# Causal mask of a stick-breaking attention kernel: two 64-row masking parts in place of one 128-row identity matmul, with the instruction order written anew

## The chip, the cores and the metric

The kernel runs on the eight cores of one Trainium2 chip. Each core computes one element of the batch (4096 tokens of width 1024) with the same program and other data; nothing is exchanged between cores. The metric is the device time in microseconds of the slowest core. Engines in the rows: PE is TensorE's matmul, PEld its weight load, DVE is VectorE, ACT is ScalarE, POOL is GpSimd, SP is the queue that issues most transfers.

## The reference

One layer: RMSNorm of x, one input projection to 5632 columns, then two branches. The attention branch has 8 heads of 64; the other is a chunked gating branch. Both are multiplied by a SiLU gate, projected up to 1024, merged with sigmoid gates, projected once more and added to x; a last RMSNorm follows. What matters here is the attention:

```
z = q k^T / 8                      # one head, query t, key s
before = s < t                     # causal, the diagonal itself excluded
log_keep  = where(before, log_sigmoid(-z), 0)
log_stick = (sum of log_keep over the keys from s to the last) - log_keep[s]
w = where(before, exp(log_sigmoid(z) + log_stick), 0)
out = w v
```

A masked score of minus 30000 makes the kept share sigmoid(-z) equal to 1, so a masked key takes nothing from the stick and gets no weight.

## The kernel before

Queries are handled in 8 tiles of 512; heads in 4 pairs `p`. A pair of a query tile is a chain; there are 32 chains. Two heads of a pair lie in partitions 0 to 63 and 64 to 127 (`HP[0]`, `HP[1]`) of the keys `kT` and the queries `qb`. A unit `z` (`pe_z`, lines 777 to 793) computes the scores of 128 keys against 512 queries for both heads: two matmuls that contract over 64 rows each (L787), one in each half of the array, each into its own 512 columns of a score buffer of 1024 columns (two such buffers, `ZP`). The keys of a unit are every G-th key of a segment of 128 G keys, so consecutive units of a segment hold neighbouring keys. The segment of a chain that lies on the diagonal has G = 4, hence four diagonal units a chain and 128 of the 576 units in all. In a diagonal unit two more matmuls (L791) add the mask to the two heads' scores: identity (128 rows) times a window of 512 columns of the table `NEGM`, whose entry is -30000 where 4j >= column - 3.

After a unit ScalarE takes the sigmoid of the score buffer into a ring of 28 slots (`act_sig`, L1010) and VectorE multiplies along the units of a segment (L1353). At a segment's end ScalarE takes the logarithm (L1020), a carry unit `c` on TensorE (`pe_c`, L801) sums logs over later keys, ScalarE takes the exponential of it (L1026), VectorE scales four ring slots at a time with it (L1361), and TensorE multiplies these with differences of v into the output (`pe_o`, L819, 64 columns of the array for each head).

Segments are grouped in 43 batches. `ENT` sets the order of the attention's units: first up to 8 score units of a batch, then the carry units of the batch before, then the rest of the scores. All other work of TensorE stands in the stream of fills (`pe_fill`): the transposes (L664) and input projections (L681, L684) of all tokens, then, tile by tile, the other branch, the gates and the output projections (L713, L719, L726, L733, L749, L759). Each of these contracts over 128 rows, mostly with 512 columns, in halves of four matmuls.

The program order on each engine is written out by hand as text tables. `PE_ORDER` is a string of counts and letters: `44f2a4f` means 44 steps of the fill stream, 2 of the attention's units, 4 of the fill stream; `o` is a group of four outputs. `ACT_ORDER` (e empties a fill's PSUM bank, a attention, r rest), `DVE_ORDER` (e, r, p products, x scalings, y chain ends) and `SP_ORDER` (f, q, z, d, y: its transfers) do the same for the other queues. `follow` plays a table. Each of these engines works strictly in its table's order, and semaphores set when a step may start.

The constants `cst` (128 x 1156) come by one transfer and are converted to bf16 by one VectorE copy (`dve_setup`); the tables of the mask are columns of it.

Of the kernel before, what the change touches and what calls it, by code (L numbers as in the profile page):

```python
# [15 lines left out]
NEG = -30000.0  # L16
# [18 lines left out]
PE_ORDER = unpacked(
    "44f2a4f2a18f2a8f2a8f2a3f2a4f2a12f2a4f2a4f2a4f2a5f2a8f2a2faoa4f2a3fo2a3fo2a4fo2a4f2a4f2a4f2a5f2a8f2a"
    "2faoa4fo2a4f2o2a3f2a4f2a4f2a2f2a2f2a4f3aoao2ao2f2a3fo2a3f2a2f2a2f2a7f2a2f2a4f2o2a3fo2a3f2a3f2a3f2a4f"
    "4ao3f2af2o2a4f2a2f2a2f2a7f2a2f2a4f2o2a3fo2a3f2a3f2a2f2a3f2a4f4aoaoa2fo2a4f2a3f2af2a2f2a5f2a6f2a2f2a"
    "4f2o2a3f2o2a3f2a3f2a2f2a3f2a3f2a5f2a4fo2a2fo2aof2afof2a3f2a3f2af2a2fa2fa4f2a3f2a3f2o2aoao7a3f2a3f2af"
    "2a4f3o2a3fo2a3f2a3f2a4f4aofo2a3fo2a2f2a2f2a4f3a3f2o2a3f2a3f2afafa5f2a3f2a4fo2a3f2o4a2f2a6f2a2fao2a2f"  # L40
    "ao2a2f2a2fa4f2a2f2a2f2o2a2fo2a2f2a2f2a5f2afa3fo2a3fo2a3f2a3f2a5f4aof2o2a3f2a2f2a2f2a4f3a3f2o2a3f2a3f"
    "2afaf2afa5f2a3f2a4fo2a3f2o5afa3f2a4f2a2fao2a2fao2ao2a2f2a2fa4f2a2f2ao2ao4fo2a4f6a5f2afa6f2o2ao12f2a"
    "3f2a3f2a3f2a3f4ao5f2o2a3f2afafa3f2a3f2a5fa3f2a2foafa4f2o2a3f2a2f2a4f2a2f2a2f2a2o2f2a2fof2afafa3f2a2f"
    "2a3fa2f2ao5f2o2a3f2a3f2a3f2a3f2a3f2a4f4ao3fofo2a3f2a3f2a3f2a2f2a3f2a5fa3f2a4fo2a3f2o2aoafa3f2a3f2a3f"
    "2a2f2a2f2a2o2f2a2fo2a2f4a4f2a2f2a4f3a3fo2f2ao2ao2ao4a13f2a5f4ao5fo2fo3f2a3f2a3f2a3f2a2f2a3f2a5fa3f2a"
    "4fo2a3f2o2aoafa3f2a3f2a3f2a2f2a2f2a2o2f2a2fo2a2f2a2fafafafafa2fa2f2afa3f2a4fo5f2o2afo2f2a3f2a3f2a3f"
    "2a3f2a3f2a4f4ao3fof2o2a3f2a3f2afafa3f2a3f2a4f2a5fa2f2a6f3o2aoa2f2a2f2a4f2a3fa2f2afafa3f4a2of2a3f2o4a"
    "3f2a2f2a7f2a4f2a5fa2f2a3f2o2a3f2o2a3f2a3f2a3f2a3f2a3f2a4f2a2f2a4f2o2a3fo2a3fo2a2f2a4f2a3f2a4f2a5f2a"
    "2fao2f2a2f2o2ao2a2f3a2fa2f2a2f4a3f2ao7f2o2a5fo2a3f2a6fa4f4o32f")
ACT_ORDER = unpacked(  # L50
    "2re2re2r3er2er6erere2ae2aer4ere2a4er2a2e2aer2ae2aer2e2a2er2a2e2a2eaearae3ar4ae2ae4aer2a2e2a2er2a2e2a"
    "2eaearae3ar4ae2ae4aere2a2e2ae2ar2a2r8ar2a3e4ae2ae4aer8aere2ae2a2e2ar2a2r4ar2a3e5aeae4aer8aere2ae2ae"
    "2are2ae2ae6a2e5ae3ae5ae5ae2ae4a2e2ae2ae4ae3ae3aea2ea3er2ar3ae3ae3re2a3r2a3ea2raraer2e3ae2a4re2a2e18a"
    "2e2ae2ae2ae6ae4aer4ae4ae2ae2ae8ar2ar2ar2a2e4a2r2e3a3eara2ra2e3a2r3e2a2ea2raer3a2e2a3r2ae2a3er2ae2ae"
    "6ae2ae2ae2ae6aer4ae2ae6a2e2ae2ae10ar2ar2ar2a2e4a2r2a3e3a2eara2ra2e5a2r3e2a2ea2raer3ae2are4a2r3e2ar2e"
    "10ae2ar4e2ae2ae8aer2a2e6ar5a2r3a2eara3e2r2a2e2ae2r2ae4r4aer2a2e3r2aea2e2aear2e2aerarae6a2e4a2e4ae2ar"
    "6a2e2ae2ae2ae2ae7a2r3ar2a2e3ara2er2a2r2ae3r4ae2a2e2r2a2e2re2ar4aer2e2area2eaer4aer12a4e6aer2a3e2ae2a"
    "e2ae7a2r3ar2a2e3ara2er2a2r2ae3r4ae2a2e2r2a2e2re2ar2area2e2area2earaeae5ar2a2e2a2e4a2e4ar2ar6a2e2ae2a"
    "e6ar2ar2ar3a2ear2er2aera2e2a2e2r2a3e2r2a2e2r2ar2a2r2e2are5a2ere4a2e8a2e2are4a2e2ae2ae2ae2ae4ar2ar6ar"
    "2ar4ar2a2eara2reaera2e2r2a3e2r3a2erar2erara3e7aear2e2a2r2are8a3e2a2e2a2e2ae2a4e4r")  # L60
DVE_ORDER = unpacked(
    "6re3rer4e5re2r7er2e7r2e3p3e2rererp3ereprep2eperpr2e2p3e2r2pe2rp2e2p3eperpr2ep2erxeryx2e2xey2pepy2rpy"
    "2pe2rp2e2p3eperpr2ep2erxerxexyexepey2pr3p2ep2rpep3rp2xrxyr2expepepy3pepepepr3erpexexexpr3py2pepe2rpe"
    "p3rprxr2e2xp2ey3pe3pepepr3erpexexexprprpy3p2eprer2pepe2p2x2ex3pepyp2e2pepe3p2epepepe2x2e2xpepepy3pe"
    "2p2epe2p2epepepxrxr2xerpepy3r2pep3r4p7rperp4rp4rpre4rp2r2e2r2xr2x3rpy2rp2rp2rprp3epe3rpr2pepe2pr4xpe"
    "peprpy2p2er3p2er2xpx3p2eper3p2er2x2py2p2erp2epre2pep2erxe2re2xp2r3p2r2e3p3rprx3rpxp3ryp4rep3repr2prp"
    "3rp4re4r2xrxp3rp3rep2rp2rp2rp2rpr3epe4rexepxr2p2epyr3p2er2p2e3xpepr3pepeprpe2xeprpy2pep3ep2rpe3pep2e"
    "rxe2re2xp2r3p2rp2e4p3rprx3rp2xp3ryp4rep3repr2prp3rp4rprp3r2x2erxp2rpe3rp2rp2rp2rp2rpr2p4ep4rexep2xre"
    "p2eyprp2er2er3p2er2pe2p2er3x2pep3ep2r2peperperpep2e3rxr2e2xp2rpy2r3pe4rpep3rprp7rprp3r2xerx4rperprp"
    "3rp2rp2rep3rpe2rp2rp3rp3e3rexrxepxepryp2epr2p2epr2pep2epr2pe3xpepr2p2er4p2ereper2p2ep2e2rerxer3xpr2e"  # L70
    "yp2r2perp2re2p4rp3r5pr2xe3rxp3reprprp3rp4rpreprp3rp5rep2rp2rep5rx3e3xp2reryprpe2pe2pr4p2er2er2p2e3xe"
    "prp2er2p2er4p2ereper2p2ep2e2rerxer3xpr2eyp2r2perp2re2p4rp3r5pr2xe3rx3rperprp3rp4rperprp3rp5rep2rp2rp"
    "2rpe2rprper3e3rx2ep3xrp2epyrpepepr2p2eprpepep2epr2pe4xpepr2p2erp2eprpepepe2rpeprereprprp2erxr3x2r2py"
    "4rp3r2prep3rp3r2eprprp3rp4rpre4rp2rp3rp3r2xer2xp2rp2rpr2p3epre2rpr2p2eprp2erp2epeprxexe2xprepypepr4p"
    "2erpe2p2ep3ep2rpepexerxer2xpereprpr2pr2epr2pep3rp4rp3rpre6rprp3rxre2r3x2rpeyrprp3rp2rp2r2eprp2re2p2r"
    "p2rp2rpr3px3e2rer3xpr7p4xy2er3er2er2er2er2er2erer3e2r2ere3r2e2r")
# [10 lines left out]
def build_nc(S):  # L87
# [62 lines left out]
    ident = cstb[:, 0:128]  # L150
# [194 lines left out]
    HP = (slice(0, 64), slice(64, 128))  # L345
# [422 lines left out]
    def pe_slot(e, r):  # L768
        if r >= 2:
            kind, x = ENT[r - 2]  # L770
            if kind == "z":
                e.wait_ge(a_sig, x + 1)
            else:
                e.wait_ge(a_x, x + 1)
        return ZP[r % 2]

    def pe_z(e, k):
        s, i = UNITS[k]
        ch, base, G, k0, b, r0, _ = SBS[s]
# [744 lines left out]
```

## Time and profile before

| | us |
|---|---|
| median of 3 runs (lowest, highest) | 1636.43 (1635.35, 1637.06) |
| profiled execution, its own time | 1637.29 |
| span of its slowest core (core 7) | 1635.7 |
| PE busy in that span | 1418.8 (87%) |
| DVE busy | 1200.3 (73%) |
| ACT busy | 1143.2 (70%) |

The span runs from the first to the last instruction of the slowest core. Busy times of matmuls overlap, since a matmul's end is modelled and the next one starts before it; what a matmul costs is read from start to start.

### The profile page before, as it was taken

What the parts mean: (1) busy time and instruction counts of PE and PEld (TensorE: products, weight loads), DVE (VectorE), ACT (ScalarE), POOL (GpSimd) and SP (SyncE); (2) the same over time, 40 slices, a digit from 0 to 9 for tenths busy, and PEclk for the clock granted to TensorE, in tenths of its full rate; (3) what the DMA queues carried; (4) which work ended last, traced back from release to release, by engine and by line L of the source; (5) the groups of instructions that cost most, each with busy time, mean ns of one, the idle gap of its engine ahead of it and who ended that gap; (6) DMA issues with size and microseconds to landing.
All of it is one profiled execution on the core that took longest, in us unless ns stands there. A gap on an engine that the chain in (4) does not pass through costs nothing.

```text
span 1635.7 us, 26473 instructions; the slowest of 8 cores (1622.3 to 1635.7 us)
## 1 busy us (share of the span) xinstructions
PE 1418.8 (87%) x7287; PEld 564.4 (35%) x7287; DVE 1200.3 (73%) x1676; ACT 1143.2 (70%) x1420; POOL 157.9 (10%) x164
## 2 busy tenths in 40 slices
PE   2659998989899889889989888998998899899787
PEld 1324343334333333333333333333333333333233
DVE  2324566767669967886797698789779879878965
ACT  2224777878779777976895687688579668768951
POOL 2101111011001001100110010011011001101101
PEclk9779999989999999999999999999999999899998
DMA  9697776556634225333534334443354344336332
GB/s 189 183 151 140 160 160 135 122 102 139 131 100 171 85 97 196 135 96 109 198 120 124 137 133 162 148 181 104 108 204 155 107 153 152 117 125 226 142 135 91
DMA packets 123806, 229.87 MB, mean 141 GB/s; under 512 B 49808, under 2 KB 88080, under 8 KB 116496
## 3 DMA queue, kind: packets, MB, share of 16 engines
q1 hardware_dynamic: 80448, 195.66, 36.8%
q0 software_dynamic: 43216, 32.51, 12.4%
q8 instruction: 65, 1.06, 0.3%
q14 instruction: 77, 0.63, 0.1%
HBM read 202.05 MB, written 53.35 MB: 156 GB/s over the span
## 4 chain that ended last, share of the span: by engine, by line
PE 60%; ACT 12%; DVE 9%; issue 9%; DMA 8%; POOL 1%; DVEq 0%; ACTq 0%; SPq 0%; POOLq 0%
PE ps L726 11%; PE ps L681 8%; PE lp L787 8%; PE ps L819 7%; PE ps L759 6%; PE ps L749 5%; DVE ring L1361 4%; ACT ring L1010 4%; PE ps L719 4%; PE lp L791 3%; PE ps L684 3%; PE ps L713 2%; ACT L L1020 2%; DMA U<-x 2%; PE lp L801 2%
## 5 line engine op out<-in xcount | busy, mean ns | idle before, releaser
L1010 ACT ACTIVATE ring<-lp 128x1024 f16<-128x1024 f32 x576 | 563.4, 1028 | 191.1 <-PE lp L787 149.2
L1353 DVE TENSOR_TENSOR ring<-ring 128x1024 f16<-128x1024 f16 x500 | 341.9, 686 | 111.6 <-ACT ring L1010 104.2
L1361 DVE TENSOR_TENSOR ring<-ring,X 128x4096 f16<-128x4096 f16 x144 | 324.3, 2285 | 49.8 <-ACT X L1026 49.7
L726 PE MATMUL ps<-U 128*128 128x512 bf16 x1024 | 249.0, 390 | 7.1 <-DVE U L1095 4.0
L787 PE MATMUL lp<-q,kT 64*128 64x512 bf16 x1152 | 214.8, 414 | 30.3 <-ACT ring L1010 17.9
L681 PE MATMUL ps<-U 128*128 128x512 bf16 x768 | 183.4, 390 | 19.7 <-ACT kT L858 17.4
L819 PE MATMUL ps<-ring,dvb 128*64 128x512 f16 x1152 | 152.9, 396 | 32.1 <-DVE ring L1361 31.6
L726 PEld LDWEIGHTS ps<-U 128*128 128x128 bf16 x1024 | 96.5, 100 | 145.8 <-issue 48.1
L749 PE MATMUL ps<-U 128*128 128x512 bf16 x512 | 129.7, 395 | 8.9 <-DVE U L1276 4.7
L787 PEld LDWEIGHTS lp<-q,kT 64*128 64x128 bf16 x1152 | 68.1, 138 | 197.3 <-issue 195.7
L719 PE MATMUL ps<-U 128*128 128x512 bf16 x512 | 124.2, 388 | 4.9 <-ACT U L882 4.2
L759 PE MATMUL ps<-U 128*128 128x512 bf16 x512 | 120.0, 382 | 4.8 <-DMA U<-w_s 4.4
L681 PEld LDWEIGHTS ps<-U 128*128 128x128 bf16 x768 | 74.1, 100 | 115.1 <-issue 38.7
L801 PE MATMUL lp<-L,cstb 128*128 128x512 f16 x272 | 78.3, 412 | 38.2 <-ACT L L1020 37.6
L1246 DVE TENSOR_TENSOR U<-ps,U 128x512 f16<-128x512 f32 x116 | 77.5, 685 | 38.4 <-PE ps L749 33.7
L1438 POOL TENSOR_TENSOR st<-st,nh 128x1 f32<-128x1 f32 x32 | 27.9, 873 | 776.0 <-DVE st L1334 775.8
L819 PEld LDWEIGHTS ps<-ring,dvb 128*64 128x64 f16 x1152 | 60.0, 111 | 115.3 <-issue 83.4
L896 ACT ACTIVATE U<-ps 128x512 f16<-128x512 f32 x99 | 58.6, 601 | 58.3 <-PE ps L726 54.3
L1026 ACT ACTIVATE X<-lp 128x1024 f16<-128x1024 f32 x76 | 76.0, 1016 | 16.4 <-PE lp L801 15.9
L1020 ACT ACTIVATE L<-ring,tiny 128x1024 f16<-128x1024 f16 x76 | 84.4, 1142 | 1.3 <-DVE ring L1353 0.7
L791 PE MATMUL lp<-cstb 128*128 128x512 bf16 x256 | 78.9, 390 | 0.0
L1434 POOL TENSOR_TENSOR st<-st,nh 128x16 f32<-128x16 f32 x16 | 51.1, 3194 | 246.5 <-DVE st L1303 246.5
(102 smaller groups left out, 1501.6 us busy)
## 6 DMA issues: line engine op xcount, KB each, us to landing
U<-w_s SPq DMA_DIRECT2D x64, 768.0 KB, 4.8
U<-w_s SPq DMA_DIRECT2D x42, 1024.0 KB, 6.2
U<-x SPq DMA_DIRECT2D x60, 512.0 KB, 6.3
out<-U POOLq DMA_DIRECT2D x32, 512.0 KB, 3.5
hT_s<-U SPq DMA_DIRECT2D x8, 1024.0 KB, 8.0
U<-hT_s SPq DMA_DIRECT2D x8, 1024.0 KB, 8.1
dvb<-dv_s SPq DMA_DIRECT2D x20, 256.0 KB, 3.6
dvb<-dv_s SPq DMA_DIRECT2D x36, 128.0 KB, 3.5
```

Of the source, the lines that this page charges most:

```text
L681: ins = e.matmul(ps, lhsT=W1[:, c, col:col + 128], rhs=hT1[t % 2][:, c, :], start=(c == 0), stop=(c == 7))
L719: ins = e.matmul(ps, lhsT=w[:, c, m * 128:(m + 1) * 128], rhs=hT3[:, c, :], start=(c == 0), stop=(c == 7))
L726: ins = e.matmul(ps, lhsT=w[:, o + c * 128:o + (c + 1) * 128], rhs=hT3[:, c, :], start=(c == 0), stop=(c == 7))
L749: ins = e.matmul(ps, lhsT=w[:, o + c * 128:o + (c + 1) * 128], rhs=(ya3 if kind == "pa" else gs3)[:, c, :], start=(c == 0), stop=(c == 3))
L759: ins = e.matmul(ps, lhsT=mT3[:, c, b * 128:(b + 1) * 128], rhs=w[:, c, :], start=(c == 0), stop=(c == 7))
L787: ins = e.matmul(ps[:, hh * 512:(hh + 1) * 512], lhsT=kT[HP[hh], p, base + i:base + 128 * G:G], rhs=qb[ch % 4][HP[hh], :], start=True, sto ...
L791: ins = e.matmul(ps[:, hh * 512:(hh + 1) * 512], lhsT=ident, rhs=NEGM[:, 3 - i:515 - i], start=False, stop=True)
L819: ins = e.matmul(OB[HP[hh], :], lhsT=dvb[b % 2][:, r0 + i, hh * 64:(hh + 1) * 64], rhs=ring[:, k % NRING, hh * 512:(hh + 1) * 512], start= ...
L1010: e.activation(out=ring[:, k % NRING, :], in_=ZP[TICK["z", k] % 2], func=AF.Sigmoid, scale=-0.125).then_inc(a_sig, 1)
L1020: e.activation(out=Lb[s % 3], in_=ring[:, kl % NRING, :], func=AF.Ln, bias=tiny).then_inc(a_ln, 1)
L1353: e.tensor_tensor(out=ring[:, k % NRING, :], in0=ring[:, (k - 1) % NRING, :], in1=ring[:, k % NRING, :], op=ALU.mult).then_inc(v_pr, 1)
L1361: e.tensor_tensor(out=ring[:, k:k + 4, :], in0=ring[:, k:k + 4, :], in1=Xb[s % 4].unsqueeze(1).to_broadcast([128, 4, 1024]), op=ALU.mult). ...
```

## The change

The 128-row mask matmuls of a diagonal unit are replaced by matmuls over 64 rows. The 512 query columns are cut at column 253 + i (i is the unit's number in its segment, 0 to 3). For each part and each head one matmul contracts over the head's own 64 partitions: the part `UPPER` adds the mask to columns 0 up to the cut, for all 128 keys (keys 64 to 127 are all masked there, so they all take row 63 of the steps), and the part `LOWER` to the columns from the cut on, for keys 64 to 127 alone. The steps table `STAIRS` has 260 columns and stands twice, in partitions 0 to 63 and in 64 to 127. So a diagonal unit has 6 matmuls instead of 4; the weights of each new one are 64 x 128 and its columns some 256. The constants keep their 1156 columns. The four order tables are other strings of the same lengths in steps (1861 for PE, 1269 for ACT, 1676 for DVE, 468 for SP) with the same count of each letter; only the interleaving of the streams differs.

```
-    NEGM = cstb[:, 640:1155]
+    STAIRS = cstb[:, 640:900]
+    UPPER, LOWER = cstb[:, 900:1028], cstb[:, 1028:1156]
...
         if diag:
-            for hh in range(2):
-                ins = e.matmul(ps[:, hh * 512:(hh + 1) * 512], lhsT=ident, rhs=NEGM[:, 3 - i:515 - i],
-                               start=False, stop=True)
+            cut = 253 + i
+            for part, lo, hi, o in ((UPPER, 0, cut, 3 - i), (LOWER, cut, 512, 0)):
+                for hh in range(2):
+                    ins = e.matmul(ps[:, hh * 512 + lo:hh * 512 + hi], lhsT=part[HP[hh], :],
+                                   rhs=STAIRS[HP[hh], o:o + hi - lo], start=False, stop=(hi == 512))
...
-    cc = np.arange(515)[None, :]
-    c[:, 640:1155] = np.where(4 * j >= cc - 3, NEG, 0.0)
+    cc = np.arange(260)[None, :]
+    c[:, 640:900] = np.where(4 * (j % 64) >= cc - 3, NEG, 0.0)
+    c[:, 900:1028] = np.where((j % 64 == s) | ((j % 64 == 63) & (s > 63)), 1.0, 0.0)
+    c[:, 1028:1156] = np.where(j % 64 == s - 64, 1.0, 0.0)
```

In the tables, read out step by step with the lists of the code, the next step on TensorE after a diagonal unit is:

| step after a diagonal unit | before | after |
|---|---|---|
| another score unit (64 rows) | 63 | 69 |
| anything else (128 rows) | 65 | 59 |

## Rows read from the trace of the kernel before

**Rows 1.** The page: span, busy time by engine, granted clock in 40 slices.
```profile
span 1635.7 us, 26473 instructions; the slowest of 8 cores (1622.3 to 1635.7 us)
PE 1418.8 (87%) x7287; PEld 564.4 (35%) x7287; DVE 1200.3 (73%) x1676; ACT 1143.2 (70%) x1420; POOL 157.9 (10%) x164
PEclk9779999989999999999999999999999999899998
```

**Rows 2.** Stages: busy time of each engine, granted clock, DMA share, GB/s.
```profile
0.00:165.00 165.00, 100.10 (x490) 44.73 (x491) 50.39 (x79) 50.28 (x74) 26.92 (x38) 0.87 0.89 167
165.00:1560.00 1395.00, 1259.94 (x6513) 494.91 (x6512) 1104.52 (x1541) 1071.30 (x1316) 126.40 (x118) 0.96 0.46 138
1560.00:1636.00 76.00, 58.77 (x288) 24.71 (x286) 45.34 (x57) 21.56 (x30) 4.53 (x8) 0.93 0.34 122
```

**Rows 3.** The same stages, PE and PEld for the mask line L791 alone.
```profile
0.00:165.00 165.00, 9.32 (x28) 1.63 (x28) 0.87 0.89 167
165.00:1560.00 1395.00, 69.57 (x228) 13.00 (x228) 0.96 0.46 138
```

**Rows 4.** The chain of waits, shares by line, of 165 to 1560 and of 0 to 165.
```profile
by line: PE ps L726 11.5%; issue 9.2%; PE lp L787 8.6%; PE ps L819 8.2%; PE ps L681 7.5%; PE ps L759 6.7%; PE ps L749 5.5%; ACT ring L1010 4.8%; DVE ring L1361 4.4%; PE ps L719 4.3%; PE lp L791 3.5%; PE ps L713 2.8%; PE ps L684 2.7%; ACT L 
...
by line: DMA U<-x 19.8%; DMA U<-w_in 15.2%; PE ps L681 14.8%; DMA dv_s<-U 7.4%; DMA ring<-msk 6.0%; DMA ring<-x 5.3%; issue 4.8%; DMA za_s<-U 4.3%; PE ps L684 2.9%; PE lp L791 2.6%; POOL U L1417 2.4%; PE ps L664 2.0%; PE lp L787 1.6%; POOL 
```

**Rows 5.** PE's timeline, 1123 to 1128: two diagonal units, then fills.
```profile
1123.95 0.41 PE L787 MATMUL lp<-q,kT 64*128 64x512 bf16 x2
1124.29 0.61 PE L791 MATMUL lp<-cstb 128*128 128x512 bf16 x2
1124.83 0.41 PE L787 MATMUL lp<-q,kT 64*128 64x512 bf16 x2
1125.17 0.61 PE L791 MATMUL lp<-cstb 128*128 128x512 bf16 x2
1125.62 1.89 PE L726 MATMUL ps<-U 128*128 128x512 bf16 x8
1127.44 0.44 PE L787 MATMUL lp<-q,kT 64*128 64x512 bf16 x2
```

**Rows 6.** PE's timeline: two score units in a row, G = 4, then G = 12.
```profile
187.03 0.62 PE L787 MATMUL lp<-q,kT 64*128 64x512 bf16 x4
187.58 0.39 PE L691 MATMUL ps<-U,cstb 128*128 128x512 bf16 x1
...
385.46 0.66 PE L787 MATMUL lp<-q,kT 64*128 64x512 bf16 x4
386.05 1.04 PE L681 MATMUL ps<-U 128*128 128x512 bf16 x4
```

**Rows 7.** PE's timeline: matmuls of 128 columns, whole array (L664).
```profile
386.92 0.61 PE L664 MATMUL ps<-cstb,U 128*128 128x128 bf16 x8
387.37 1.89 PE L681 MATMUL ps<-U 128*128 128x512 bf16 x8
```

**Rows 8.** PEld's timeline at 1423: the two loads of a score unit.
```profile
1423.25 0.11 PEld L787 LDWEIGHTS lp<-q,kT 64*128 64x128 bf16 x2 [0.84 <-issue]
```

**Rows 9.** Waits of PE, then of ACT, 165 to 1560: total us, times, longest.
```profile
PE lp L801 <- ACT L L1020: 37.6, 23, 4.9
PE ps L819 <- DVE ring L1361: 29.4, 32, 2.1
PE lp L787 <- ACT ring L1010: 17.9, 29, 1.4
PE lp L787 <- ACT X L1026: 10.8, 20, 1.0
...
ACT ring L1010 <- PE lp L791: 39.9, 43, 3.8
```

More of the change, by code:

```diff
@@ L35 @@
 PE_ORDER = unpacked(
[L36 to L49, printed above, removed]
-ACT_ORDER = unpacked(
[L51 to L60, printed above, removed]
@@ L61 @@
-DVE_ORDER = unpacked(
[L62 to L76, printed above, removed]
@@ new lines @@
+    "44f2a2f2a20f2a7f2a9f2a3f2a2f2a14f2a4f2a4f2a4f2a5f2a8f2a2fa2fo2fa2fo2a4fo2a2fo2a3f2a3f2a4f2a4f2a5f2a"
+    "8f2a2fa2foa2f2ao3fo2aof2a6f2a3f2a3f2a3f2a9fafa4fafafoafa3fo2a2fo2a3fo2a3f2a4f2a4f2a3f2a5f2o2a3fo2a3f"
+    "2a3f2a2f2a8f2a2f2a4f2o2a3fo2a3f2a3f2a2f2a5f4a2o2a3fo2a3f2a2f2a3f2a2fafa5f2a2f2a4f2o2a3fo2a3f2a3f2a2f"
+    "2a2f2a3f2a6f2a2f2afo2f2ao2f2a3f2o2a3fafa2f2a5f2a5f2a5f2a2f2a4f2o2ao3ao6afa2fafa2f2a2f2a5f2o2a3f2o2a"
+    "3f2a3f2a2f2a2f2a6f2a2f2afo2fo2a3fo2a3fo2a2f2a5f2a3f2a5fo2a3fo2aof3afa6fa2f2afoa2fa2fo2a5f2af2a3fafa"
@@ new lines @@
+    "2f2a2o2f2a2fo6a3fa2f2a3fo2a3f2a3fo2a3f2a6f4aofo2a3fo2a2f2a2f2a4f3a3f2o2a3f2a3f2afafa4f2a3f2a4fo2a3fo"
+    "2a2fo3afa6fa2f2afoa2fa2fo2a5f2af3a2fa4f4a2o2a2fo2a2f3a2fafa2fa2fa2f2a3fo2a3f2a3f2o2a3f2a3f2a5f4ao2fo"
+    "2a3fo2a3f2a2f2a2f2a4faf2a3fo2a3fo2a3fo2a3f2a3f2af2a2f2a4f3o2a4f2a3f2a6f2a3fafaf2a2fao3fo2af2ao5a2fa"
+    "3f2a2f2a5f2o2a3fo2a3f2a2f2a2f2a5fa2f2a3f2o2a3fo2a3f2a3f2a3f2afafa4f2a3f2a4fo2a3fo2a2fo4af2a4f2a6faf"
+    "2ao2fo2a3fo2a3fo4a3f2afa3fa3f4ao3f2ao2f4ao2af2a2f2a4f3a2fo2a3f2o2aof2a3f2a3f2a3f2a3f4ao3fo2a3fo2a3f"
@@ new lines @@
+    "2a3f2a2f2a2f2a5fa2f2a5fo2a3f2o2afo2a5f2a4f2a3f2a4f2a2f2a2of2a3fo2a2f2a4f2a2f5afa4fa5fo2a3f2o2a3fo2a"
+    "3f2a3f2a3f2a3f2a3f2a4f4ao4fo2a3f2o2a3f2a2f2a3f2a3f2a4f2a5f3a6f2o2a3f2o2a3f2a3f2a4f2a3f2a2f2a5faf3a2o"
+    "ao3ao2a3fafaf2a7f2a4f2a5fa2f2a3f2o2a3fo2a3fo2a3f2a3f2a3f2a3f2a3fafa3fo2a4fo2a3f2o2a3f2af2a4f2a4f2a6f"
+    "2a6f2a2fao3fo2a3fo2a2fo9afa5f2a2f2a2fo2ao2a5f2o3f2a6fa4f4o32f")
+ACT_ORDER = unpacked(
+    "2re2re2r5er2er5er2aere2a4er2e2ar4e2aere4are2a4e2aere2aere2a2eae2ae3ar2aer2ae4aer2ae2a2e2aer2a2e2a2ea"
+    "earae3ar2ae2ae7aereae2a2e3ar2a2r3e3aer4a2e2ar8aeraeae4a2e3arae2reae3are2ae3aer7aer2a2e2ae2ar2ae6a3e"
+    "4ae2ae5ae5ae4ae2ae4ae2ae2ae2ae4ae4a2e2a2e2a2e2ra2e3a3rare2ra3e3raea2erae3ae2a2re2re2ae18aeae3a2e4a2e"
+    "4ae6ar2e4a2e8ar3arar4a2e3a2r2e2a3ea3ra2ea2r3e2a2ea2rear3a2er3ae2ar2ere2ae2are10ae2ae2ae2ae6aer4ae2ae"
+    "6a2e2ae2ae8ar3arar4a2e3a2r2e2a3ea3ra2ea2r3e2a2ea2rear3aere5ar2a3e2r4ae2ae8ae2ar2ae2ae2ae2ae6a2e4are"
+    "4ae2ae6ar4ar2ar6a2e2a2r2eaear2eae2r3a3rereae2rea2rea2e4aea2erer2ar2ae13aeae2ae2ae2ae3ar3a2e2ae2ae2ae"
+    "2ae8ar3arar4a2e4a2ra2e2a2r2aera4r3e2a2e2r2ae2ar2aer2e3aer2eaear5aer12ae4ae2ae2ae4ae2ar2ae6ae2ae2ae2a"
+    "e2ae7ar2arar4a2ear2eara2rae3r2a2r3e4aer2aere2r2ae2a2e2aer2eaeare3ar7a2e4a2e4a2e4arar7a2e2ae2ae6ar3ar"
+    "ar3a2e2a2r2eaer2e2a2r2e2a2r3e2a2e2r2ar2a2r2e3ar3e5a2ere12a2e2are4a2e2ae2ae2ae2ae3arar7ar3ar2ar4a2ear"
+    "a2reaera3e4r2e2a3e3re3aea2e2raea2e4arerar17a3e2a4e2ae2a4e4r")
@@ new lines @@
+DVE_ORDER = unpacked(
+    "6re3rer4e3re2r2erer6e6repe2repep2e2reprer2epep2e2repe2pe2rep3e2pe2rperer2p3epep2ep2erxereyrxereyxexy"
+    "prpry4pe2rp2e2p3eperpr2ep2erxere2xeyxe2pyper3pepep2rep2r2erp2ererx2exrx3eyrpexpepy2pe2pr3pexexe2repx"
+    "e2repyrpeprpre3peperp3erexexepxr2prpy2p2ep2rpe2p2x3epx2pepy2pep2e2p2e2p2epexexepx3pypepe2pepe2pep2e"
+    "2p3exexepxpxr2p2ry3p3repep3rpre6rep9reprp4rp2r2e2r2xrx3rxp2rpy2rp2rprpep3e2rp2r2p2epr2pxpxepe2xr3pyp"
+    "epepr2peper2pep2er2x2epr2x2pep2ery2peprpep2erxereperxrxprpr2pr2e2p3rprx6rpxe4rpye3rprprp3rp4reprprp"
+    "4r2xe2rx3rp2rp2rp2rp2rprp3er2p2rerx2eprpxpepeprpypepepr2e2xpxepr3pepeprpe2xeprpy2pep3erprpe2p2erxere"
+    "perxrxprpr2pr2e2p3rprx6rpxe4rpye3rprprp3rp4rp2erprp3rp2rp2r2xerx2rp2rp2rp2rpr2p4ep4rpepeprxep2epr2xp"
+    "epepry4p2er2pe2xpeprxe3p2epr3p2er2eprexpepxerxepreprypre2prpr3p2er3x3r2p4rerpe2r2p4rp4re5rp4rpe2rp5r"
+    "p2rxerx2repx2rp2ry2rprp2erp2e2r2prpepxeprpx2epxr5p2er3p3eprxexeprx2pepypeprpep3erpr2pe2p2erxereperxr"
+    "xprprpr2p2e4p3repe4rprx2rxe4r2xep3rprprpy3rp4re2prprp5rpre2rp2rpe2rp4rxrx3epe2rx2rpe4pepr5p2er2xp2xe"
+    "2pypepr3p3epr4p2er2xpx3p2er4p2ereper2pep2e2rex2epr3xrpr2eyp2rpe3rpe4r2p3r2pre3rp3rprprp2r2xerx4rperp"
+    "rp3rp2rpe3rp2rp2rpe2rp2rpr2p4erp3rp2exr2x2expr3pyp2epr2p2eprpepep2epr2pe2xpepr2x2epr2p2eprpepepe2rpe"
+    "pererprprpr2expx3r2xp4ryp3r2pre3rp3r2eprprp3rp4reprprp5rpre2rp3r3xrp2rx2rpr2p4erp3rpepe2pr2p2erp2epe"
+    "prxexepr2xpepeprpy3p2erpepep2ep2erprpepexerxrepe2xeprp2r3pr2eprpep3rp5rp3re6rep5rp4rp4rxerx2rpe2x3re"
+    "pey2rp2rp2rp2rpr3p4erp3r4pxpxp2x7p4xy2er3er2er2er2er2er2erer3e2r2ere3r2e2r")
@@ L77 @@
 SP_ORDER = unpacked(
-    "15fq5f3q4f2z2f2z8fq4d9fq4fq4f4d3fq6fq5fy2fz2fy2fzyz4dqyz6fq7fyfz3f2dyzq3fy3fzf2dqyfz9f2dqyz6f2dqyfz"
-    "10f2dqyz4f2dyfzq11f2dfyqz9f2dyqz5f2dyqfz2fdyz2fq2d2fdyfz2fq3f2dfdyz5fq2d3fdyz2f2dq2fdyz6f2dqfdyz5f2d"
-    "q3fdyz4f2d3fq3fdyfz5f2dq2fdyfz3f2dfq6fdyzf2dfq5fdyz5f2dfq6fdyzf2dfq7fdyz4f2d7fdy6f2d4fdy8f2d6fdy11f")
+    "15fq5f3q7f2zf2z9f4dq4fq4fq9f4dq6fq5fy3fzfy2fzy4dyzqz6fq8fyf2dzy2fzq13fyfqzf2dy2fz5f2dqy2fz10f2dqyz4f"
+    "2dqyfz10f2dyqz10f2dqyfz5f2dqyfz2f2dyfqz4fdy2fzq3f2dfdyfz4fq2d3fdyfzfq2d2fdyfz2fq3f2dfdyfz4f2dq4fdyz"
@@ L81 @@
+    "2f2dq4fdyfz3f2dq5fdfyz2f2dq3fdyfz6f2dq2fdyz5fq2d2fdyfz3f2dq6fdyz6f2dq3fdyfz4f2d6fdy6f2d5fdy5f2d10fdy"
+    "9f")
 BY_VECTOR = (
```

## The prediction

> **What bounds the kernel now.** I read the page first: PE is busy 87% of the span, DVE 73%, ACT 70%, and the granted clock is near full after the first tenth [rows 1]. Then the stages: in the first 165 us PE is busy for 100 of 165 us with the transfers at 0.89; from 165 to 1560 us it is busy for 1260 of 1395; the last 76 us hold no diagonal unit's mask [rows 2, 3]. Then the chain of waits. In the long stage PE's lines lead it and no other engine has a line above 5%; in the first 165 us transfers lead it [rows 4]. So the long stage is PE's, with dependency gaps in it, and the first stage is not. The gaps are listed by the waits: 37.6 us for ScalarE's logarithm ahead of the carry unit, 29.4 us for VectorE's scaling, 28.7 us (17.9 + 10.8) for free score buffers [rows 9].
>
> Last I took PE's cost from start to start. Eight fills of 512 columns and the entry into a 64-row pair take 1.82 us (1125.62 to 1127.44): eight times 0.216 and 0.09 for the entry [rows 5]. So 0.216 us is a 128-row matmul of 512 columns and 0.09 a change between 128 and 64 rows.
>
> **What a diagonal unit costs now.** Scores to mask 0.34 us (1123.95 to 1124.29); mask to the next score unit 0.54, mask to a fill 0.45 [rows 5]. The unit takes 0.88 us when a score unit follows and 0.79 when a 128-row step follows. The tables give 63 of the first and 65 of the second: 63 x 0.88 + 65 x 0.79 = 106.8 us.
>
> **What it costs after.** The scores and both mask parts are 64-row pairs, so the change to 128 rows inside the unit goes, and between two diagonal units none is left. Scores to the first part: two score units with G = 4 and the exit take 0.55 us (187.03 to 187.58), the exit pair 0.216 + 0.09 = 0.31, so one pair repeats after 0.24; with G = 12 it is 0.28 [rows 6]. I take 0.24, for the masks' weights lie side by side, nearer to G = 4 than to 12.
>
> A 64-row pair of 256 columns is not in the trace. Columns set the cost otherwise: 128 of them take 0.056 us with a weight load each (0.45 us for 8), 512 take 0.216 [rows 5, 7]. So 256 columns stream in 0.11, which is the lower end. The upper end is a full pair's 0.24 [rows 6]: half the columns can't take longer than all. Between them I add the 0.03 by which the G = 4 pair repeats later than its columns ask, and get 0.14.
>
> A unit then takes 0.24 + 0.14 + 0.11 + 0.09 = 0.58 us ahead of a 128-row step, and 0.24 + 0.14 + 0.14 = 0.52 ahead of a score unit. The new table has 59 and 69 of these: 34.2 + 35.9 = 70.1 us. PE is relieved of 106.8 - 70.1 = 36.7 us. With 0.11 for a short pair it is 0.55 and 0.46, in all 64.2, a relief of 42.6; with 0.24 it is 0.79 and 0.72, in all 96.3, a relief of 10.5.
>
> **How much of it reaches the end.** 114 of the 128 units lie in the long stage (228 of 256 recorded matmuls); the 14 before it lie where transfers lead the chain, and I count them at nothing [rows 3, 4]. That leaves 36.7 x 114 / 128 = 32.7 us. On the chain of the long stage the mask has 3.5% of 1395 us, 48.8 us, of its 69.6 us of busy time [rows 3, 4]: 70% of it sits on the path that sets the end. 32.7 x 0.70 = 22.9 us. The other 30% lies in stretches that end with another engine; there PE only waits longer.
>
> A second effect is counted at nothing: ScalarE waits 39.9 us in 43 places for the mask's end [rows 9], and the scores will be ready some 0.3 us earlier. Where that wait is on the path it is the same time that PE's relief already counts.
>
> **What else changes.** The constants keep their size, so the transfer and VectorE's copy cost the same. ScalarE, VectorE and SP execute the same instructions with the same count of each letter; only the interleaving differs. Other row-mode changes on PE nearly balance: stretches of 64-row work fall from 301 to 290 by the tables, stretches of outputs rise from 106 to 114; by 0.09 to 0.18 us each that is under 2 us either way. The 256 added matmuls and weight loads are in the sum above. What the new interleaving is worth by itself the trace can't show. The tables allow two counts. From a batch's last score unit to its first carry unit there are 566 fill steps over 43 batches, against 559. From the first carry unit to the first output of the batch there are 239 fill and score steps against 219, and the least goes from 0 to 2, which covers VectorE's scaling a little better. I take it at nothing and give it 10 us either way: about a third of the 29.4 and of the 37.6 us of these waits, somewhat less for the second.
>
> **The sum.** The profiled span is 1635.7 us, the execution's own time 1637.3 with 1.6 around the span, and the median of the runs 1636.4, 0.9 lower. 1637.3 - 22.9 = 1614.4, and 0.9 lower 1613.5. I forecast 1613 us, with its own range 1600 to 1624 (22.9 with 0.11 a short pair becomes 26.6, and 10 us for the interleaving).
>
> **Rivals.**
>
> *The short pairs wait for their weights.* Every 64-row pair needs two loads, and the mask's pairs reload the very rows that the pair before still uses. If a load can't lie beside a matmul of the same rows, each pair costs 0.11 for its two loads, which lie beside each other, and 0.11 for its columns, 0.22 [rows 7, 8]. A unit takes 0.24 + 0.22 + 0.22 + 0.09 = 0.77 or 0.68, in all 59 x 0.77 + 69 x 0.68 = 92.4; the relief is 14.4, of which 14.4 x 114 / 128 x 0.70 = 9.0 arrive: 1627 us. Against it: score pairs repeat after 0.24 to 0.28 [rows 6], where columns and an uncovered load would be 0.216 + 0.11 = 0.33. For it: the 0.03 to 0.06 that they do lose. The rule behind this rival is in the Trainium skill, "TensorE: Matmul & The Clock Gate", section on packing small matmuls: a weight load overlaps matmuls in flight only when its row group differs. By that rule this rival's 1627 us would be the time; the trace agrees with it in part, 0.03 to 0.06 us lost of a load's 0.11.
>
> *The time comes back as waits.* PE arrives earlier at the same logarithms and scalings, and the gaps of rows 9 grow by what the masks lose: 1633 to 1640, no change. For it: PE already stands for 37.6 and 29.4 us before these. Against it: the fills are free to move into the gap, and no other engine is busy over 79% of the long stage (1104.5 of 1395) [rows 2].
>
> *Slower.* One place decides: the carry unit's wait for the logarithm (L801 on L1020), 37.6 us over 43 batches, 0.87 each [rows 9]. The new table has thin cover more often: 7 fill steps or fewer between last score and carry in 6 batches, against 2 before. The gain of 22.9 is gone once this wait grows by 0.53 us a batch; if it doubles, the time is 1613.5 + 37.6 = 1651. Against it: four more thin batches at the longest wait seen, 4.9 us, are 19.6 us and don't reach it alone.
>
> *More than forecast.* All 32.7 us of the long stage arrive, or 38 with 0.11 a pair, since the new interleaving closes gaps too: 1596 to 1604.
>
> **How the numbers follow.** Forecast 0.60, weights 0.11, no change 0.10, slower 0.11, more 0.08. About 0.2%, 3.3 us, is what a measurement of this kernel can tell from no change. Faster is the forecast, the weights and more, 0.79; same 0.10; slower 0.11. The range reaches from 1597, nearly the whole of the stronger case, to 1638, which takes in the weights and most of no change; left out are slower, the end of no change and the end of more, just under 0.2.
>
> **What would show it.** In the changed trace: scores to the first mask part at 0.24 us, part to part at 0.14 (0.22 would be the weights' rival), a diagonal unit 0.58 or 0.52 from start to start; PE's row changes inside and between diagonal units gone. The long stage shorter by some 23 us, the first 165 us unchanged. PE's waits for L1020 and L1361 within some 10 us of 37.6 and 29.4: if they grow by 20 the time has come back there, if by 40 the slower rival holds. The forecast is wrong if the short pairs repeat at 0.24, or if PE's waits take up what the masks lost.

## The result, and the profile after

The changed kernel takes 1570.03 us (1569.55 to 1572.33, 4 runs). The ratio to the kernel before is 0.9597, 95% interval 0.9580 to 0.9614: 66 us faster, where 24 were forecast and 1597 us was the lower end of the range.

The page of after, span and busy time by engine, against [rows 1]:

```profile
span 1567.9 us, 26985 instructions; the slowest of 8 cores (1550.4 to 1567.9 us)
PE 1365.9 (87%) x7543; PEld 562.9 (36%) x7543; DVE 1194.3 (76%) x1676; ACT 1144.0 (73%) x1420; POOL 171.9 (11%) x164
```

PE's busy time falls by 53 us, and its share stays at 87%. VectorE and ScalarE do what they did before, in a shorter span.

PE's timeline of after, two diagonal units and a fill (start us, duration us, engine, line), against [rows 5]:

```profile
1007.99 0.41 PE L789 MATMUL lp<-q,kT 64*128 64x512 bf16 x2
1008.24 0.38 PE L795 MATMUL lp<-cstb 64*128 64x254 bf16 x4
1008.45 0.38 PE L789 MATMUL lp<-q,kT 64*128 64x512 bf16 x2
1008.67 0.38 PE L795 MATMUL lp<-cstb 64*128 64x253 bf16 x4
1008.99 0.39 PE L715 MATMUL ps<-U 128*128 128x512 bf16 x1
```

From scores to masks it is 0.25 and 0.22 us; the four mask matmuls take 0.21 ahead of a score unit and 0.32 ahead of a fill. So a unit takes 0.46 or 0.53 to 0.54 us, against 0.88 and 0.79 before. With the counts of the tables, 69 x 0.46 + 59 x 0.53 = 63 us: PE is relieved of 106.8 - 63 = 44 us, where 36.7 were forecast.

The mask line of after, instructions of one line (count, duration ns least/median/most):

```profile
L795 PEld LDWEIGHTS lp<-cstb x512: 92/94/148, 81.7 to 1437.2; 64*128 64x128 bf16 x171
L795 PE MATMUL lp<-cstb x512: 268/270/418, 81.9 to 1437.3; 64*128 64x256 bf16 x43, 64*128 64x254 bf16 x22, 64*128 64x259 bf16 x22, 64*128 64x257 bf16 x21
```

Four of these in 0.21 us mean that a pair repeats after some 0.11 us (0.109 is the median over the eight cores at full clock). A load of 0.094 us on top of that would show, so the loads lie beside the matmuls.

PE's waits of after, 165 to 1500 us (total, times, longest), against [rows 9]:

```profile
PE ps L823 <- DVE ring L1365: 25.3, 29, 2.1
PE lp L789 <- ACT ring L1014: 25.1, 43, 1.3
PE lp L805 <- ACT L L1024: 21.6, 18, 3.5
PE lp L789 <- ACT X L1030: 10.3, 17, 1.0
```

PE did not give the time back there. The wait for the logarithm falls from 37.6 to 21.6 us, and the wait for a free score buffer grows by 7.

The gain of 66 us is more than the 44 us of PE's time that the masks save. So the experiments first part the masks from the tables.

### The profile page after: what moved, and what is told of

It is laid out like the page before. It is cut to its first block, busy times and chain, and to the rows that moved or that the text cites. A ratio compares the mean times of both kernels' runs of the same rounds, so it can differ in the third digit from the quotient of the medians.

```text
span 1567.9 us, 26985 instructions; the slowest of 8 cores (1550.4 to 1567.9 us)
## 1 busy us (share of the span) xinstructions
PE 1365.9 (87%) x7543; PEld 562.9 (36%) x7543; DVE 1194.3 (76%) x1676; ACT 1144.0 (73%) x1420; POOL 171.9 (11%) x164
## 4 chain that ended last, share of the span: by engine, by line
PE 60%; ACT 12%; issue 10%; DVE 9%; DMA 7%; POOL 1%; DVEq 0%; ACTq 0%; SPq 0%; POOLq 0%
PE ps L728 12%; PE ps L683 9%; PE ps L823 7%; PE lp L789 7%; PE ps L751 6%; PE ps L761 5%; ACT ring L1014 4%; DVE ring L1365 3%; PE ps L721 3%; PE ps L686 3%; PE ps L715 3%; PE lp L805 2%; DMA U<-x 2%; ACT L L1024 2%; DMA U<-w_s 2%
## 5 line engine op out<-in xcount | busy, mean ns | idle before, releaser
L728 PEld LDWEIGHTS ps<-U 128*128 128x128 bf16 x1024 | 95.1, 99 | 144.0 <-issue 46.6
L789 PEld LDWEIGHTS lp<-q,kT 64*128 64x128 bf16 x1152 | 68.0, 138 | 176.7 <-issue 174.3
L1442 POOL TENSOR_TENSOR st<-st,nh 128x1 f32<-128x1 f32 x32 | 38.1, 1192 | 784.2 <-DVE st L1338 784.1
L683 PEld LDWEIGHTS ps<-U 128*128 128x128 bf16 x768 | 72.6, 100 | 117.8 <-issue 46.2
L823 PEld LDWEIGHTS ps<-ring,dvb 128*64 128x64 f16 x1152 | 59.2, 112 | 111.6 <-issue 81.1
L1250 DVE TENSOR_TENSOR U<-ps,U 128x512 f16<-128x512 f32 x116 | 77.6, 685 | 22.9 <-PE ps L751 22.0
L805 PE MATMUL lp<-L,cstb 128*128 128x512 f16 x272 | 75.0, 397 | 22.2 <-ACT L L1024 21.6
L751 PEld LDWEIGHTS ps<-U 128*128 128x128 bf16 x512 | 47.5, 100 | 79.2 <-issue 31.7
```

Source lines behind the costliest of these rows:

```text
L683: ins = e.matmul(ps, lhsT=W1[:, c, col:col + 128], rhs=hT1[t % 2][:, c, :], start=(c == 0), stop=(c == 7))
L728: ins = e.matmul(ps, lhsT=w[:, o + c * 128:o + (c + 1) * 128], rhs=hT3[:, c, :], start=(c == 0), stop=(c == 7))
L751: ins = e.matmul(ps, lhsT=w[:, o + c * 128:o + (c + 1) * 128], rhs=(ya3 if kind == "pa" else gs3)[:, c, :], start=(c == 0), stop=(c == 3))
L805: ins = e.matmul(ps[:, hh * 512:(hh + 1) * 512], lhsT=nLater if j == s else nOnes, rhs=Lb[j % 3][:, hh * 512:(hh + 1) * 512], start=(j == ...
L823: ins = e.matmul(OB[HP[hh], :], lhsT=dvb[b % 2][:, r0 + i, hh * 64:(hh + 1) * 64], rhs=ring[:, k % NRING, hh * 512:(hh + 1) * 512], start= ...
```

## The experiments

In each run the kernel before was timed on the same chip, and ratios are to it.

### Tables alone, masks alone, no masks

`tables_only` is the kernel before with the four new strings; `mask_only` is the changed kernel with the four old strings.

> The kernel before with its 128-row mask, played by the four new order tables. Theory M (the masks' relief of PE, 45 us by the changed kernel's own start-to-start times, explains the gain almost alone, the tables only follow it): 1630 to 1637. Theory T (the new tables are worth some 25 us by themselves, whatever the mask costs): 1607 to 1615. Theory J (the tables are fitted to the cheap mask, so they pay only with it): 1637 or slower, up to 1650.

Measured: ratio 0.9722 (0.9692 to 0.9752), 45 us faster with the old mask.

> The 64-row masks in the old order tables. Theory M: 1580 or less, most of the 67 us. Theory T: 1590 to 1600, the 40 us that lie in the long stage. Theory J: 1605 to 1625, PE's relief turns into waits in tables that were made for the dear mask. The recorded prediction's rate of 0.70 would give 1637 - 45 x 0.89 x 0.70 = 1609.

Measured: 0.9907 (0.9882 to 0.9931), 15 us faster. The two add up to 60 of the 66 us, and the tables are worth three times the masks. Theory M falls. Theory J falls with `tables_only`, as the tables pay without the cheap mask, though `mask_only` lies in its range. Theory T was right that the tables have a worth of their own, but it gave them 25 us and the masks 40, so it had the order of the two wrong.

`nomask_new` and `nomask_old` leave out the mask matmuls:

```
-            rhs=qb[ch % 4][HP[hh], :], start=True, stop=not diag)
-        if diag:
-            ...
+            rhs=qb[ch % 4][HP[hh], :], start=True, stop=True)
```

> The changed kernel without any mask matmul on the diagonal (the scores of later keys stay in, so the output differs): PE loses another 59 x 0.23 + 69 x 0.19 = 27 us. If relief of PE reaches the end in full in these tables: 1543. At 0.70: 1551. If the tables' waits now set the time: 1565 or more.

Measured: 0.9556 (0.9532 to 0.9580). Against 0.9597 that is some 7 us, 5 either way, for some 28 us of PE. (The 27 expected took 0.19 us from a unit ahead of a score unit; 0.46 - 0.24 is 0.22.)

> The kernel before without any mask matmul (the scores of later keys stay in, so the output differs): PE loses 106.8 - 63 x 0.24 - 65 x 0.31 = 71 us. In full: 1565. At 0.70: 1587. If the old tables' waits take up what PE loses (theory J): 1600 or more.

Measured: 0.9887 (0.9838 to 0.9935): 18 us for 71 us of PE. Both pass on about a quarter. So most of PE's time in the diagonal units doesn't reach the end, in either set of tables.

### Where in the run: by equal work

To compare runs with other orders, I took the start of each score unit in the trace and the matmuls that stand ahead of it in the run's table (each at its unhindered time, masks left out). That gives the time at equal work, here the length of six stretches in us, as the median of the eight cores of one profiled execution each:

| kernel | 1 | 2 | 3 | 4 | 5 | 6 |
|---|---|---|---|---|---|---|
| before | 189.5 | 59.9 | 200.9 | 196.4 | 457.4 | 522.7 |
| tables_only | 176.7 | 59.2 | 182.8 | 182.5 | 452.4 | 526.4 |
| mask_only | 188.0 | 57.5 | 193.4 | 191.9 | 452.9 | 520.4 |
| after | 176.0 | 57.2 | 178.4 | 179.1 | 448.5 | 520.6 |

In the kernel before, the stretches end near 190, 250, 450, 650 and 1105 us. The tables win 13 us in the first and 32 us in the third and fourth; after 650 us they win 5 and lose 4. The masks win 12 us in the third and fourth, and 7 after it.

Two runs test that by splicing: the new strings up to a step at which both sets have played the same steps, the old ones from there.

> The kernel before (128-row mask) with the new tables up to TensorE's step 260 (of 1861, about 270 us into the old run) and the old ones from there. By equal work done, the new tables are 15 us ahead at that point. If that lead is the tables' and is kept: 1618 to 1623. If a lead made in the stretch where transfers lead the chain is lost again in waits: 1630 to 1637.

Measured: 0.9934 (0.9914 to 0.9953), 11 us faster: the lead of the first stretch is the tables', and most of it is kept.

> The kernel before (128-row mask) with the new tables up to TensorE's step 1346 (about 1190 us into the old run) and the old ones from there. If all the tables' gain is made in the first two thirds, as the comparison by equal work says: 1583 to 1593, the time of the new tables throughout. If the old tables' last third is itself worse: 1595 to 1610.

Measured: 0.9749 (0.9723 to 0.9775), 41 us: nearly all of the 45. So some 30 us are won between step 260 and step 1346, by the order alone.

The masks were split in the same way, with the old tables. The wide form has the two parts over all 128 rows. This is the edit of `mask_early`; `mask_late` has `ch >= 18`, and `mask_wide` the wide form in every chain:

```
+                    rows = HP[hh] if ch < 18 else slice(0, 128)
-                    ...lhsT=part[HP[hh], :], rhs=STAIRS[HP[hh], o:o + hi - lo]
+                    ...lhsT=part[rows, :], rhs=STAIRS[rows, o:o + hi - lo]
```

> Old tables; the 64-row masks in chains 0 to 17 alone, in the later ones the same two parts over all 128 rows (the same table entries twice, so masked scores get twice the constant; 128-row cost, 4 matmuls of half the columns). Relief of PE: 72 of 128 units, 25 us. Theory E (PE's time is worth something only up to about 650 us, where the projections run; later it is free): as fast as the 64-row masks everywhere, 1616 to 1620. Theory U (PE's time is worth the same third everywhere): 1624 to 1629.

Measured: 0.9935 (0.9909 to 0.9961), 11 us for 25 us of PE.

> Old tables; the 64-row masks in chains 18 to 31 alone, the wide form (same two parts over all 128 rows, twice the constant) in chains 0 to 17. Relief of PE: 56 of 128 units, 20 us, all after 640 us. Masks in chains 0 to 17 alone gave 0.9935. Theory E (PE's time is free after 650 us): 1632 to 1637. Theory U (a third everywhere): 1627 to 1630.

Measured: 0.9976 (0.9957 to 0.9995), 4 us for 20 us of PE. Early and late add up to the masks' 15 us. PE's relief passes on 0.43 before 650 us (0.26 to 0.60 by the interval) and 0.20 after (0.04 to 0.35). Theory U fits both: its third lies in either interval. Theory E fits less well: `mask_early` misses its range (1616 to 1620 us, measured 1626), and `mask_late` lies just below its 1632 to 1637. That early time is worth more than late time is not shown.

> Old tables; the two-part mask with all four matmuls over 128 rows in every chain (twice the constant on masked scores). The columns and the count of matmuls are those of the change, only the rows differ. If the change of rows and the lack of pairing are what the old mask cost: the same as before, 1633 to 1639. If half the columns in each matmul were the saving: 1615 to 1625.

Measured: 1.0000 (0.9984 to 1.0015). Twice as many matmuls of half the columns win nothing while they take 128 rows. A unit takes 0.88 us ahead of a score unit, as with the old mask, and two matmuls of one part take 0.23 us where the 64-row pair takes 0.11. What the new masks save is the pairing and the row changes.

### The first stretch

ScalarE's waits, 60 to 190 us, of before and then of tables_only (total, times, longest):

```profile
ACT U L906 <- DMA U<-x: 38.3, 7, 19.6
```

```profile
ACT U L907 <- DMA U<-x: 21.9, 3, 15.8
```

PE's timeline ahead of the stall, of before:

```profile
97.97 5.34 PE L681 MATMUL ps<-U 128*128 128x512 bf16 x24
120.73 1.87 PE L681 MATMUL ps<-U 128*128 128x512 bf16 x4 [17.42 <-ACT kT L858]
```

and of tables_only:

```profile
93.23 7.07 PE L682 MATMUL ps<-U 128*128 128x512 bf16 x32
100.13 0.61 PE L665 MATMUL ps<-cstb,U 128*128 128x128 bf16 x8
100.80 1.67 PE L682 MATMUL ps<-U 128*128 128x512 bf16 x7
102.40 0.41 PE L788 MATMUL lp<-q,kT 64*128 64x512 bf16 x2
102.74 0.61 PE L792 MATMUL lp<-cstb 128*128 128x512 bf16 x2
103.28 0.41 PE L788 MATMUL lp<-q,kT 64*128 64x512 bf16 x2
103.62 0.61 PE L792 MATMUL lp<-cstb 128*128 128x512 bf16 x2
...
116.85 1.44 PE L682 MATMUL ps<-U 128*128 128x512 bf16 x3 [12.62 <-ACT kT L859]
```

In both, ScalarE stands at a block of x that lands late, and PE runs dry behind it. In the new order PE has a transpose, 15 more projections and two diagonal units done before it stalls, and the stall is 5 us shorter. One feature of that was tried by itself, a swap in ScalarE's string (the three evictions ahead of the wait):

```
-    "...erere2ae2aer4ere2a4er..."
+    "...erere2ae2a4erere2a4er..."
```

> The kernel before with one edit of ScalarE's table: the three evictions of keys (L858) that stood behind the wait for a block of x at 119 us now stand ahead of it. If that order is what the old tables lose in the first 190 us (13 us against the new ones): 1622 to 1626. If the later issue of the transfer or the other tables make it: 1631 to 1637.

Measured: 0.9999 (0.9980 to 1.0018). The swap alone wins nothing. PE's timeline of `act_first`, and then ScalarE's, show why:

```profile
116.08 5.58 PE L681 MATMUL ps<-U 128*128 128x512 bf16 x16 [10.76 <-ACT kT L858]
```

```profile
114.31 1.06 ACT L906 ACTIVATE U<-U 128x1024 bf16<-128x1024 f32 x1 [13.94 <-DMA U<-x]
127.84 1.06 ACT L906 ACTIVATE U<-U 128x1024 bf16<-128x1024 f32 x1 [11.90 <-DMA U<-x]
```

PE's stall is shorter than with the new tables, 10.8 us against 12.6. But ScalarE then stands for 11.9 us at the next block of x, where it stood for 4.1 before and 3.6 with the new tables. The transfer issued next for x starts at 114.5 us here, at 119.3 before and at 100.3 with the new tables. So PE's stall is not what the 13 us hang on; the earlier issue goes with them, but it was not tried by itself.

### The middle: waits, clock, and work moved into the waits

The same equal work, stretches 3 and 4, as windows (PE, PEld, DVE, ACT, POOL busy, granted clock, DMA share, GB/s). Of before:

```profile
253.00:654.00 401.00, 364.78 (x1896) 142.11 (x1891) 296.40 (x382) 308.69 (x365) 30.99 (x34) 0.95 0.50 128
```

and of tables_only:

```profile
238.00:606.00 368.00, 345.51 (x1820) 139.36 (x1853) 282.54 (x373) 292.69 (x357) 34.96 (x36) 0.99 0.53 140
```

For the same PE work the new order has done less of the attention's work in this stretch, so VectorE and ScalarE had 14 to 16 us less to do. The granted clock is 0.99 against 0.95. PE's waits in these windows, of before:

```profile
PE lp L801 <- ACT L L1020: 11.4, 8, 3.0
PE ps L819 <- DVE ring L1361: 5.0, 7, 1.2
PE lp L787 <- ACT X L1026: 3.9, 7, 1.0
```

and of tables_only:

```profile
PE ps L820 <- DVE ring L1362: 3.6, 4, 1.3
PE lp L788 <- ACT ring L1011: 2.5, 7, 0.5
...
PE lp L802 <- ACT L L1021: 2.3, 2, 1.3
```

The long waits of the carry unit are gone. In the trace of before the granted clock falls to its lower of two levels, 1.2 GHz, behind some of these waits: at 286.9 us, for example, just after a carry for which PE had stood 3.0 us. Two causes are thus at hand: the waits themselves, and the clock after them. `warm_carry` fills the waits with matmuls whose result is overwritten:

```
         ps = pe_slot(e, TICK["c", s])
+        for _ in range(WARM.get(s, 0)):
+            e.matmul(ps[:, 0:512], lhsT=nOnes, rhs=cstb[:, 0:512], start=True, stop=True)
```

> The kernel before with 149 matmuls of 512 columns added that compute nothing used, 4 to 23 of them just ahead of the 15 carry units that waited over 1 us for the logarithm, as many as the wait holds. Theory C (part of what the old tables lose is TensorE's clock at 1.2 GHz after these waits, 31 of 397 us in the middle stretch against 5 in the new tables): 1622 to 1632, fewer stretches at half clock after carry units. If the clock after the waits costs nothing that ends late: 1633 to 1640.

Measured: 1.0017 (0.9991 to 1.0044). Over the whole run the clock did rise (`warm_carry`, span and mean granted clock; 0.960 and 0.958 were the dies' medians before):

```profile
die 0 (median of its cores): 1626.0 us, clock 0.966
die 1 (median of its cores): 1625.8 us, clock 0.966
```

and nothing came of it. But in the stretch where the tables win, the filler gave back little of the clock. Its window and the carry's wait in it, on the slowest core:

```profile
253.00:654.00 401.00, 373.87 (x1948) 147.42 (x1946) 295.26 (x383) 312.21 (x370) 31.55 (x35) 0.97 0.49 129
PE lp L805 <- ACT L L1024: 1.7, 3, 1.4
```

The carry's wait is nearly filled, 1.7 us against 11.4. Yet the median clock of the eight cores in this window is 0.97, against 0.96 before and 0.99 to 1.00 with the new tables. So theory C is not decided: the run hardly changed the clock where it would have to count. An estimate bounds it: the step from 0.96 to 0.99 or 1.00 over 401 us is 12 to 16 us of PE's time, half of the 32 us at most, and no run that relieved PE passed on all of its time. What the run does show is that 149 matmuls, 32 us of PE's time, cost nothing in these waits.

`later_carry_old` puts real work into these waits: 16 fill steps that followed 8 carry units stand ahead of them, in PE's string alone.

> The kernel before with one edit of TensorE's table: ahead of 8 of the 15 carry units that waited over 1 us for the logarithm, 1 to 3 of the fill steps that follow them (16 steps in all, 13.9 us of PE work) are moved forward into the wait. Theory W (these waits are a real loss of the old tables, so work moved into them is won): 1622 to 1628. If the steps that follow then wait in their turn for ScalarE or VectorE: 1632 to 1638.

Measured: 1.0225 (1.0188 to 1.0261), 37 us slower. PE's waits, 165 to 1560 us:

```profile
PE ps L819 <- DVE ring L1361: 29.9, 29, 1.9
PE ps L719 <- ACT U L882: 26.6, 10, 5.6
PE lp L787 <- ACT ring L1010: 18.7, 32, 1.4
PE lp L801 <- ACT L L1020: 16.0, 14, 3.0
```

and VectorE's there:

```profile
DVE ring L1361 <- ACT X L1026: 75.3, 34, 8.6
```

against 44.6 us on that line before:

```profile
DVE ring L1361 <- ACT X L1026: 44.6, 31, 4.2
```

The carry's wait halved, as meant (37.6 to 16.0). But the fills moved forward now wait for ScalarE (L719 on L882, 4.2 us before, 26.6 now), and the carry comes later, so the exponential and VectorE's scaling do too. I read the wait as the time of a path through three engines, which reached its end through PE. ScalarE's table was left as it was, so it empties the banks of the moved fills at their old place; whether moving that along would have paid was not tried.

> The changed kernel with the same edit at 6 carry units that waited over 1 us (12 fill steps, 10.4 us of PE work). If work moved into the waits is won: 1560 to 1564, the fastest so far. If not: 1568 to 1573.

Measured: 0.9710 (0.9671 to 0.9749), 18 us slower than the changed kernel. Of the versions here that compute the whole layer none beats it.

### Which engine

Three runs leave out part of one engine's work in the changed kernel.

> The changed kernel with the 500 products along a segment (L1357, 0.69 us) on 512 of the 1024 columns: the second head's products are left out. VectorE loses some 160 of 1194 us, PE and ScalarE nothing. If VectorE's work and latency set the last two thirds: 1500 or less. If PE sets them: 1560 to 1570. If the fixed orders pass a part on, as with PE's relief (a third): 1515 to 1530.

```
-        ...out=ring[:, k % NRING, :], in0=ring[:, (k - 1) % NRING, :], in1=ring[:, k % NRING, :]
+        ...out=ring[:, k % NRING, 0:512], in0=ring[:, (k - 1) % NRING, 0:512], in1=ring[:, k % NRING, 0:512]
```

Measured: 0.9514 (0.9496 to 0.9532), 14 us less than the changed kernel. VectorE's busy time falls by 123 us (1194.3 to 1071.3), not by 160.

> The changed kernel with the sigmoid of the scores on 512 of the 1024 columns from the 29th unit on: the second head's is left out. ScalarE loses some 230 of 1144 us, PE and VectorE nothing, and the score buffers come free 0.4 us earlier each. If ScalarE's work and latency set the last two thirds: 1480 or less. If PE sets them: 1560 to 1570. If a third is passed on: 1490 to 1500.

```
+        cols = slice(0, 1024) if k < NRING else slice(0, 512)
-        ...out=ring[:, k % NRING, :], in_=ZP[TICK["z", k] % 2]
+        ...out=ring[:, k % NRING, cols], in_=ZP[TICK["z", k] % 2][:, cols]
```

Measured: 0.9494 (0.9467 to 0.9521), 17 us for 221 us of ScalarE's work (1144.0 to 922.7 us busy).

> The changed kernel with 7 of the 8 matmuls of each gate fill (L728) on 256 instead of 512 columns: half of the gates' sums is left out. PE loses 128 x 7 x 0.108 = 97 us, all after 420 us, and all of it in fills. If PE's time in fills sets the end, in full: 1473. At the quarter that the masks' relief brought in the new tables: 1546. If less: 1550 to 1565.

```
+                    cols = slice(0, 256 if c else 512)
-                    ins = e.matmul(ps, ..., rhs=hT3[:, c, :], ...)
+                    ins = e.matmul(ps[:, cols], ..., rhs=hT3[:, c, cols], ...)
```

Measured: 0.9370 (0.9335 to 0.9406), 37 us for 97 us of PE. Even in dense fills only 0.38 of PE's time arrives. Per microsecond PE's work is worth the most (0.20 to 0.48 in these runs), VectorE's 0.11 and ScalarE's 0.08, and none is worth one. My reading, which no run tests by itself, is that in orders fixed in advance for four queues each piece of relief soon meets a step that waits for another queue.

## Why the prediction was wrong, step by step

**The interleaving.** "I take it at nothing and give it 10 us either way" is the step that failed, and most of the miss: 45 us measured. The bound was a third of two of PE's waits. But an order moves more than those waits: by equal work 13 us came from the first 190 us, which I had set aside as led by transfers, and the rest from the stretch to 650 us, where waits, clock and the share of attention all moved. The counts of letters that I took from the tables (566 against 559, 239 against 219) told nothing of it.

**How much of PE's relief arrives.** The rate 0.70, from the mask's share of the chain of waits, was nearly twice too high. With the 14 early units at nothing it let 22.9 of 36.7 us arrive, 0.62; measured are 15 of 44 us in the old tables, 0.34. In the new ones the masks bring 0.9597 / 0.9722, that is 1.3% or 21 us, 0.48. A line's share of the chain tells how long it stood on one path. It doesn't tell how close the next path is. By itself this error would have made 1613 too fast; the tables turned the sign of the miss. That the 22.9 us lie near the masks' 15 to 21 us is in part luck, as the relief was put too low and the rate too high.

**PE's cost of a unit.** 0.58 and 0.52 us were forecast, 0.53 and 0.46 measured; a relief of 36.7 was forecast, 44 measured, just past the 42.6 that go with the shortest pair. The term that was mis-sized is the short pair (0.14 against 0.109). Scores to mask is 0.24, as forecast, in the first unit of two and 0.22 in the second.

**The row changes** inside and between diagonal units are gone, as said, and `mask_wide` shows that they and the pairing together are the saving.

**The first stretch.** Unchanged by the masks, as said (189.5 and 188.0), but not by the tables.

**PE's waits** were to stay within 10 us of 37.6 and 29.4; the first fell by 16, the second stayed.

**The rivals.** The weights' rival is refuted: part follows part after 0.109 us on the same rows, with 0.094 us of loads beside it. The kernel before had shown as much: eight matmuls over all 128 rows, with a load each, repeat after 0.056 us [rows 7]. One sentence of the Trainium skill, "TensorE: Matmul & The Clock Gate", section on packing small matmuls, lets a load overlap a matmul only when its row group differs. Here both mask parts of a head have the same rows, and the trace disagrees with that sentence: the measurement decides. The same section also lets a load into the background weight buffer go ahead, and the trace is in line with that. The time did not come back as waits, and the carry's wait, at which the slower rival was to decide, shrank. That wait is no measure of the time either: `later_carry_old` halved it and lost 37 us. "More than forecast" had the right side and named the interleaving, but stopped at 1596, because it allowed the tables no more than the closing of gaps that were seen.

**What stays open.** Where the tables win is shown (`new_first_stretch`, `new_to_chain27`), and that they win without the new masks. Which feature of them wins is not. Filler in the carry's waits, work moved into those waits and the early evictions were tried one by one, and none gave a gain. Not tried were the earlier issue of x in the first stretch, a clock near 1.00 in the middle stretch with the old order, the smaller share of attention there, and the new order of the middle stretch behind the old first one.

## What to carry to other kernels

When a change rewrites the orders of all queues, treat the orders as a change of their own, and give them a range that is several per cent wide where the order is fixed for several queues that wait for each other (here they were worth 45 us, 2.8%); counts of steps don't bound it. Don't take a line's share of the chain of waits for the rate at which its relief arrives: here 0.70 on the chain, 0.62 of all the relief, was 0.34 in time. A wait ahead of a step that other engines need is not free room: moving 16 steps into such waits in one queue cost 37 us.

## What the runs showed of the hardware

Two 64-row matmuls of 253 to 259 columns, one in each half of the rows and each with weights of its own, repeat as a pair after 0.109 us in the changed kernel (median of 816), while score units with strided weights repeat after 0.24 (G = 4) to 0.28 us (G = 12) for 512 columns [rows 6]. Over all 128 rows the same two mask matmuls take 0.23 us (`mask_wide`). TensorE's granted clock rose from 0.96 to 0.966 with filler work in `warm_carry`, and the time didn't move; in the stretch from 253 to 654 us it rose only from 0.96 to 0.97.
